# First tile scaled and turned for the second layers inside the expert stream, bias tiles flipped there too, stages joined at the stream's end and at the layer seam

**Trace summary.** One profiled execution on the slowest core, in us unless ns is written; L12 is line 12 of the kernel. 1 busy time (PEld: TensorE's weight loads), 2 busy tenths in 40 slices (PEclk: granted clock), 3 DMA queues, 4 the chain that ended last, 5 costly groups with the idle time before them and its releaser, 6 DMA issues. The chain is left out here.

```text
span 2726.7 us, 28955 instructions
## 1 busy us (share of the span) xinstructions
PE 2111.8 (77%) x10366; PEld 1091.1 (40%) x10366; DVE 1360.2 (50%) x3598; ACT 721.2 (26%) x2054; POOL 602.6 (22%) x530
## 2 busy tenths in 40 slices
PE   7987777666677786777684555559998998999897
PEld 5644423111233342343251111148464646755453
DVE  3143685666778456877458775430224322012432
ACT  0120233323344323353333333200132400022330
POOL 0000243334433333334334544400000000000000
PEclk9988899776788797888797877779999998999899
DMA  5354799999999999999999999964313043430331
GB/s 171 131 201 142 288 416 419 419 419 415 416 368 398 412 419 413 377 382 399 419 420 389 410 421 422 377 216 155 118 37 136 32 177 124 154 114 27 120 109 69
DMA packets 206695, 753.35 MB, mean 276 GB/s; under 512 B 23717, under 2 KB 66725, under 8 KB 140757
## 3 DMA queue, kind: packets, MB, share of 16 engines
q0 software_dynamic: 73728, 536.90, 48.1%
q1 hardware_dynamic: 111120, 195.35, 20.2%
q10 hardware_dynamic: 21704, 19.26, 2.4%
HBM read 750.34 MB, written 1.12 MB: 276 GB/s over the span
## 5 line engine op out<-in xcount | busy, mean ns | idle before, releaser
L1644 PE MATMUL psum<-expert_rows,coefs_on_diagonal 64*64 64x512 f32 x4096 | 684.0, 775 | 463.4 <-ACT coefs_on_diagonal L2008 461.6
L2207 POOL DMA_INDIRECT expert_rows<-in_peer_uv,expert_ids x512 | 597.7, 1167 | 1153.0 <-PE psum L1644 827.8
L1745 DVE SCALAR_TENSOR_TENSOR expert_rows<-expert_rows,x 128x1024 f32<-128x1024 f32 x512 | 626.6, 1225 | 405.7 <-DMA expert_rows<-in_peer_uv,expert_ids 395.7
L1644 PEld LDWEIGHTS psum<-expert_rows,coefs_on_diagonal 64*64 64x64 f32 x4096 | 145.6, 159 | 832.3 <-ACT coefs_on_diagonal L2008 644.6
L1998 ACT ACTIVATE gelu_dots<-dots 128x2 f32<-128x2 f32 x256 | 52.1, 204 | 928.5 <-DVE expert_rows L1745 928.3
L295 PE MATMUL psum<-xT,ring 128*128 128x256 f32 (+2 forms) x1088 | 243.1, 387 | 3.2 <-DVE bias_rows L635 2.1
L295 PEld LDWEIGHTS psum<-xT,ring 128*128 128x128 f32 (+2 forms) x1088 | 199.9, 184 | 47.6 <-issue 4.5
L496 PE MATMUL psum<-ring,xT 128*128 128x512 f32 (+2 forms) x448 | 217.6, 585 | 0.0
L2008 ACT ACTIVATE coefs_on_diagonal<-ident,coefs 128x128 f32<-128x128 f32 x512 | 177.4, 393 | 8.3
L295 PE MATMUL psum<-ring,xT 128*128 128x512 f32 (+1 forms) x384 | 160.8, 580 | 5.2 <-DVE num L1064 3.3
L1365 PEld LDWEIGHTS psum<-xT,ring 128*128 128x128 f32 x768 | 112.1, 201 | 87.9 <-issue 82.0
(11 more groups left out here) (439 smaller groups left out, 2184.7 us busy)
## 6 DMA issues: line engine op xcount, KB each, us to landing
ring<-in_w_in SPq DMA_DIRECT2D x64, 1024.0 KB
ring<-in_w_ada SPq DMA_DIRECT2D x24, 1024.0 KB
ring<-in_peer_w_q SPq DMA_DIRECT2D x24, 1024.0 KB
ring<-in_mlstm_w_in SPq DMA_DIRECT2D x16, 768.0 KB
ring<-in_rglru_w_in SPq DMA_DIRECT2D x16, 768.0 KB
expert_rows<-in_peer_uv,expert_ids POOLq DMA_INDIRECT x512
ring<-in_w_out_b SPq DMA_DIRECT2D x8, 1024.0 KB
ring<-in_w_o SPq DMA_DIRECT2D x8, 1024.0 KB
```

Of the source, the lines that this page charges most:

```text
L1644: last = pe.matmul(psum[64 * half:64 * half + 64, 2 * t + m, :], diag[tokens, n % DIAGS, tokens], rows[tokens, at_, D + half * 512:D + (ha ...
L1745: dve.scalar_tensor_tensor(out=rows[:, at_, 0:D], in0=rows[:, at_, 0:D], scalar=1.0, in1=x[:, n // TILE % NT, :], op0=ALU.mult, op1=ALU.mu ...
L2207: pool_.indirect_dma_start(out=rows[:, n % ROWS, :], out_offset=None, in_=table, in_offset=bass.IndirectOffsetOnAxis(ap=ids[:, at_:at_ + 1 ...
```

**Timings so far.**

| | before |
|---|---|
| median of 3 runs | 2718.08 us (2717.71 to 2725.05) |
| profiled execution | 2728.51 us, span 2726.7 us |
| PE busy | 2111.8 us, 77% of the span |
| DVE busy | 1360.2 us, 50% |
| ACT busy | 721.2 us, 26% |
| POOL busy | 602.6 us, 22% |
| DMA read | 750.34 MB, mean 276 GB/s |

**Computes.**

```python
def first_block(x, mem, ...):
    for i in range(DEPTH):
...
        ha = cross_attention(xq, mem, xattn_w_kv[i])
        mix = jnp.concatenate([hm, ha], axis=-1) @ w_out[i]
        x = layer_norm(DN_ALPHA * x + mix, ln1_g[i], ln1_b[i])
        y = peer_ffn(x, peer_w_q[i], peer_subkeys[i], peer_u[i], peer_v[i])
        x = layer_norm(DN_ALPHA * x + y, ln2_g[i], ln2_b[i])
    return x

# peer_ffn, for each of 256 tokens: 8 heads x 16 of 16384 experts
        eid = jnp.take_along_axis(cand_id.reshape(n, PEER_HEADS, PEER_TOPK * PEER_TOPK), fi, axis=-1)
        gw = jax.nn.softmax(fv, axis=-1)
        u = u_tab[eid]
        act = jax.nn.gelu(jnp.einsum('nhkd,nd->nhk', u, xb).astype(jnp.float32), approximate=False)
        coef = (gw * act).astype(x.dtype)
        return jnp.einsum('nhk,nhkd->nd', coef, v_tab[eid])

def rms_norm(x, g):
    xf = x.astype(jnp.float32)
    y = xf * lax.rsqrt(jnp.mean(xf * xf, axis=-1, keepdims=True) + EPS)
    return (y * g.astype(jnp.float32)).astype(x.dtype)

# dilated_attention_group: the bias of a head and group depends on the distance of query and key
    bias = bias_tab[t5_bucket(jnp.maximum(j, 0) * r)].astype(jnp.float32).transpose(2, 0, 1)
...
    s = jnp.where(valid[None, None, :, None], s + bias, NEG_INF)

def hybrid_layer(x, mod, norm_g, w_in, ...):
    shift, scale, gate = jnp.split(mod, 3, axis=-1)
    h = rms_norm(x, norm_g) * (1 + scale[:, None]) + shift[:, None]
    a_qkv, a_z, m_cq, m_ckv, m_kr, m_z, merge = jnp.split(h @ w_in, SPLIT_IDX, axis=-1)
    y_a = dilated_mixer(a_qkv, rel_bias) * jax.nn.silu(a_z)
    y_m = mla_mixer(m_cq, m_ckv, m_kr, q_norm_g, w_uq, kv_norm_g, w_ukv, cos, sin) * jax.nn.silu(m_z)
    g_a, g_m = jnp.split(jax.nn.sigmoid(merge), 2, axis=-1)
    merged = g_a * (y_a @ w_out_a) + g_m * (y_m @ w_out_b)
    return x + gate[:, None] * (merged @ w_o)

def second_block(x, c, positions, w_ada, b_ada, ...):
    c_act = jax.nn.silu(c)
    for l in range(DEPTH):
        mod = c_act @ w_ada[l] + b_ada[l]
        x = hybrid_layer(x, mod, ...)
    return rms_norm(x, final_norm_g)
```

**Modification.**

1. While the fourth expert tile is streamed (slots from `3 * TILE` on, TILE = 128), token tile 0 is already final. Its mean square, the inverse root, and the inverse on a diagonal are made there; one product of `x` with that diagonal scales and transposes at once (`rms_turn`), and VectorE writes `xT` with gain and shift as per-partition columns (`modulate`). The columns are loaded by six DMAs of 1,024 single numbers each (`load_mod_cols`).
2. The bias tiles are loaded there too, 8 loads of 384 rows of 1 KB in place of 16 loads, all issued by ScalarE in one go, and flipped one head every six slots with 2 products by TensorE and 2 copies by ScalarE. The narrower tile for the first queries is now read as a part of the wide one.
3. The stage of the stream has no end of its own: TensorE goes on to the products of v for tile 0, then turns tile 1, then makes those of v for tile 1, z, q and k. TensorE waits at the stream's end until VectorE has read the last sums from PSUM. The ring may take the new weights two slots earlier.
4. At the layer seam the out products are made tile by tile, tile 0 is scaled and turned after the first product of tile 1, and the stage goes on into the products of layer 1 in the same way.

```diff
+    def rms_mean_square(dve, t):
+        v = chains["vector"]
+        for half in range(2):
+            v(dve.bn_stats(rms_st[:, half, :], x[:, t, half * 512:(half + 1) * 512]))
+        v(dve.bn_aggr(rms_mv[:, :], rms_st[:, :, :].rearrange("p a b -> p (a b)")))
+        v(dve.scalar_tensor_tensor(out=rms_var[:, :], in0=rms_mv[:, 0:1], scalar=rms_mv[:, 0:1], in1=rms_mv[:, 1:2],
+                                   op0=ALU.mult, op1=ALU.add))
+        dve.tensor_scalar(rms_var[:, :], rms_var[:, :], RMS_EPS, None, ALU.add).then_inc(rms_ready.sem, 1)
+    def rms_root(act, j):
+        act.wait_ge(rms_ready.sem, j + 1)
+        act.activation(rms_sd[:, :], rms_var[:, :], ACT.Sqrt).then_inc(rms_rooted.sem, 1)
+    def rms_inverse(dve, j):
+        v = chains["vector"]
+        dve.wait_ge(rms_rooted.sem, j + 1)
+        v(dve.reciprocal(rms_sd[:, :], rms_sd[:, :]))
+        v(dve.tensor_tensor(rms_tmp[:, :], rms_sd[:, :], rms_sd[:, :], ALU.mult))
+        v(dve.tensor_tensor(rms_tmp[:, :], rms_tmp[:, :], rms_var[:, :], ALU.mult))
+        v(dve.tensor_scalar(rms_tmp[:, :], rms_tmp[:, :], -0.5, 1.5, ALU.mult, ALU.add))
+        dve.tensor_tensor(rms_sd[:, :], rms_sd[:, :], rms_tmp[:, :], ALU.mult).then_inc(rms_inverted.sem, 1)
+    def rms_on_diagonal(act, j):
+        act.wait_ge(rms_inverted.sem, j + 1)
+        if j:
+            act.wait_ge(h_ready.sem, j)
+        act.activation(rms_diag[:, :], ident[:, :], ACT.Copy, scale=rms_sd[:, :]).then_inc(rms_diagonal.sem, 1)
+    def rms_turn(pe, j, out, half):
+        t = j % NT
+        if half == 0:
+            pe.wait_ge(rms_diagonal.sem, j + 1)
+        for i in range(4):
+            kt = 4 * half + i
+            last = pe.matmul(out[:, i * P:(i + 1) * P], x[:, t, kt * P:(kt + 1) * P], rms_diag[:, :], start=True, stop=True)
+        return last
+    def modulate(dve, j, out, half):
+        layer, t = j // NT, j % NT
+        for i in range(4):
+            kt = 4 * half + i
+            last = dve.tensor_scalar(xT[:, kt, t * P:(t + 1) * P], out[:, i * P:(i + 1) * P],
+                                     mod_cols[:, layer, 0, kt:kt + 1], mod_cols[:, layer, 1, kt:kt + 1],
+                                     ALU.mult, ALU.add)
+        return last
+    def load_mod_cols(act):
+        act.wait_ge(mod_stored.sem, 16 * DEPTH)
+        with nc.allow_non_contiguous_dma("small parameters"):
+            for layer in range(DEPTH):
+                act.dma_start(mod_cols[:, layer, 0, :], a["norm_g_2"][layer].rearrange("(k p) -> p k", p=P))\
+                    .then_inc(mod_cols_in.sem, 16)
+                for i in range(2):
+                    act.dma_start(mod_cols[:, layer, 1 + i, :],
+                                  a["mod_scratch"][layer][i * D:(i + 1) * D].rearrange("(k p) -> p k", p=P))\
+                        .then_inc(mod_cols_in.sem, 16)
+    def mod_gains(dve):
+        dve.wait_ge(mod_cols_in.sem, 16 * 3 * DEPTH)
+        for layer in range(DEPTH):
+            chains["vector"](dve.scalar_tensor_tensor(
+                out=mod_cols[:, layer, 0, :], in0=mod_cols[:, layer, 2, :], scalar=1.0, in1=mod_cols[:, layer, 0, :],
+                op0=ALU.add, op1=ALU.mult))
...
+    bias = nc.alloc_sbuf_tensor_at("bias_tiles", [P, DA_H, DA_G * T], F32, offset=second_start)
+    skew_sem.claim(16 * DA_H)
+    def skew_loads(act):
+        scr = a["scratch"]
+        for h in range(DA_H):
+            src = bass.AP(scr.tensor, h * DA_G * SPAN, [[1, P], [SPAN, DA_G], [1, T]])
+            act.dma_start(bias[:, h, :], src).then_inc(skew_sem.sem, 16)
+    keep.update(bias=bias, skew_loads=skew_loads)
...
+            def flip(h):
+                pe.wait_ge(skew_sem.sem, 16 * DA_H)
+                for part, (c0, wide) in enumerate(((0, 512), (512, DA_G * T - 512))):
+                    name = ("flip", h, part)
+                    made(pe.matmul(take(name)[:, 0:wide], exchange[:, :], keep["bias"][:, h, c0:c0 + wide],
+                                   start=True, stop=True), name)
...
+                yield 3 * TILE + 26
+                for half in range(2):
+                    made(rms_turn(pe, 0, take(("hT", half)), half), ("hT", half))
+                for h in range(DA_H):
+                    yield 3 * TILE + 44 + 6 * h
+                    flip(h)
...
+            for name in last_on.values():
+                signal, count = read_at_bank[name]
+                pe.wait_ge(signal.sem, count)
+            pe.wait_ge(key_scores_read.sem, kr0 + C)
+            pe.wait_ge(sums_read.sem, len(tiles))
...
-                        v(dve.scalar_tensor_tensor(out=xh, in0=xh, scalar=ALPHA,
-                                                   in1=psum[64 * half:64 * half + 64, 2 * t + m, :],
-                                                   op0=ALU.mult, op1=ALU.add))
+                        ins = dve.scalar_tensor_tensor(out=xh, in0=xh, scalar=ALPHA,
+                                                       in1=psum[64 * half:64 * half + 64, 2 * t + m, :],
+                                                       op0=ALU.mult, op1=ALU.add)
+                        if half and m:
+                            ins.then_inc(sums_read.sem, 1)
+                            dve.wait_ge(sums_read.sem, k + 1)
+                        else:
+                            v(ins)
...
+                yield 3 * TILE + 16
+                mod_gains(dve)
+                rms_mean_square(dve, 0)
+                yield 3 * TILE + 20
+                rms_inverse(dve, 0)
+                for half in range(2):
+                    yield 3 * TILE + 30 + 2 * half
+                    ins = modulate(dve, 0, ready(("hT", half)), half)
+                    freed(ins, ("hT", half))
+                signal, count = read_at_bank[("hT", 1)]
+                dve.wait_ge(signal.sem, count)
+                dve.tensor_copy(rms_tmp[:, :], rms_tmp[:, :]).then_inc(h_ready.sem, 1)
...
+                yield 3 * TILE + 2
+                load_mod_cols(act)
...
+                yield 3 * TILE + 18
+                rms_root(act, 0)
+                yield 3 * TILE + 24
+                rms_on_diagonal(act, 0)
+                yield 3 * TILE + 26
+                signal, count = read_at_bank[("out", 1, 7)]
+                act.wait_ge(signal.sem, count)
+                keep["skew_loads"](act)
+                for h in range(DA_H):
+                    yield 3 * TILE + 46 + 6 * h
+                    for part, (c0, wide) in enumerate(((0, 512), (512, DA_G * T - 512))):
+                        name = ("flip", h, part)
+                        if part == 0:
+                            ready(("flip", h, 1))
+                        freed(act.copy(keep["bias"][:, h, c0:c0 + wide], ready(name)[:, 0:wide]), name)
...
-        stage(pool=pool, tensor=tensor, vector=vector, scalar=scalar)
-        weights.hold = (added.sem, ad0 + slots - 1)
...
+        keep["stream"] = dict(pool=pool, tensor=tensor, vector=vector, scalar=scalar)
+        weights.hold = (added.sem, ad0 + slots - 3)
...
-        rv, rs = rms_norm(lambda t: x[:, t, :], lambda t: h_tok[:, t, :], D, mod[:, 1, :], sq, ss)
-        def scalar(act):
-            if layer == 0:
-                keep["load_norm"](act)
-            rs(act)
-            if layer == 0:
-                keep["skew_loads"](act)
-            act.wait_ge(params_in.sem, need)
-        def vector(dve):
-            v = chains["vector"]
-            def gain():
-                dve.wait_ge(params_in.sem, need)
-                v(dve.scalar_tensor_tensor(out=mod[:, 1, :], in0=mod[:, 1, :], scalar=1.0, in1=normg[:, :],
-                                           op0=ALU.add, op1=ALU.mult))
-            rv(dve, gain)
-            for t in range(NT):
-                v(dve.tensor_tensor(h_tok[:, t, :], h_tok[:, t, :], mod[:, 0, :], ALU.add))
-        stage(vector=vector, scalar=scalar)
-        transpose_stage([(lambda t, c=c: h_tok[:, t, c * P:(c + 1) * P], xT[:, c, :]) for c in range(KD)])
...
+        rv_ = weights.add([(w, 0, P, KD)], 3072, 512, 3)
+        rz = weights.add([(w, 0, P, KD)], 4608, 512, 1)
         rq = weights.add([(w, 0, P, KD)], 0, 512, 3)
         rk = weights.add([(w, 0, P, KD)], 1536, 512, 3)
-        rv_ = weights.add([(w, 0, P, KD)], 3072, 512, 3)
-        rz = weights.add([(w, 0, P, KD)], 4608, 512, 1)
         x_k = lambda k: xT[:, k, :]
         four = [(0, 0, 0, P), (0, T, P, P), (1, 0, 2 * P, P), (1, T, 3 * P, P)]
+        before = keep.pop("stream") if layer == 0 else keep.pop("layer_end")
+        j0 = layer * NT
         def tensor(pe):
-            product(pe, [(rq, "features", x_k, four), (rk, "features", x_k, four), (rv_, "tokens", x_k, None),
-                         (rz, "tokens", x_k, None)])
+            before["tensor"](pe)
+            for t in range(NT):
+                if t:
+                    for half in range(2):
+                        rms_turn(pe, j0 + 1, psum[:, 6 + half, :], half).then_inc(rms_turned.sem, 1)
```

(112 more changed lines are left out.)

15 lines of the change are left out of this document (2 added, 13 removed).

**Forecast.** The prediction took DMA engines to bound the stream and TensorE the second layers. Gains of 54 us less costs of 23 us gave 31 us, so 2687 us, 8 times in 10 between 2668 and 2706.

**Outcome.** New time over old: 0.9883, so faster.

| | before | changed |
|---|---|---|
| median | 2719.11 us (2717.71 to 2725.05, 4 runs) | 2688.41 us (2685.59 to 2691.17, 4 runs) |
| ratio to before | 1 | 0.9883, 95% interval 0.9864 to 0.9901 |
| profiled execution | 2728.51 us, span 2726.7 us | 2687.56 us, span 2685.7 us |
| PE busy | 2111.8 us (77%) | 2084.0 us (78%) |
| ACT busy | 721.2 us (26%) | 730.7 us (27%) |

The kernel became 30.7 us faster. The two profiled executions lie 41.0 us apart, because that of the kernel before was 9 us above its median.

What follows compares the result with a forecast made beforehand.

Steps and rivals of the forecast that it cites:

- the largest term of the costs: In the stream: the added loads' packets, 28 us of all 16 engines at 48 ns each, taken as 20 us.
- the hold of ScalarE: In the stream: issuing eight bias loads holds ScalarE; eight row buffers hide most of it, 3 us are left.
- The stream's end: Between the stream's last sums and layer 0's first product: 37.2 us of TensorE waiting shrink, 29 us gained.
- The bias flip: In layer 0, from the end of the products to the last flip copy: of 17.9 us about 17 go.
- The layer seam: Between the layers: of nearly 16 us, two turns and a hand-off, 8.4 us, stay; 8 us gained.
- The loads in the stream: In the expert stream: added loads cost 20 us of packets on DMA engines and 3 us of ScalarE, 23 us.
- The strongest way to a slower kernel: In the full stream, fourteen issues each hold ScalarE 4 us, gathers stop: 56 us stall, about 2740 us; slower chance 0.05.

Runs made afterwards that it cites:

- run 9: Not a run number: the words are "a run 9 us above its median", the profiled run of the kernel before, no edit, 2728.51 us.

**Why the prediction was right.**

The prediction said 2687 us and the kernel took 2688.4 (2719.1 before). The main cause of the gain is that TensorE no longer waits at three places of the second layers: 56 us of waiting went. 21 us of it were given back in the expert stream, about half of that because ScalarE was held by its own DMA issues. With those issues spread out, and nothing else changed, the kernel took 2674.1 us (2688.7 for the changed kernel measured once more).

The mechanism that was forecast, waits of TensorE removed against DMA work added to a full stream, is what the traces show. That the number came within 2 us is in part luck: the largest term of the costs was twice too big, the hold of ScalarE was three to four times too small, and the two nearly cancel.

- **The stream's end, said to give 29 us.** Between VectorE's getting the last sums and the first product there were 37.2 us (1775.15 to 1812.34); now there are 4.1 us (1790.23 to 1794.28) and a later pause of 3.6 us for the turn of tile 1. That is 29.5 us. Overlapping the norm of tile 1 with the products of tile 0 is the smaller part: with tile 1 turned first, the stretch up to the first scores was 6.6 us longer. The remaining 23 us come from what no longer stands there. The prediction put most of the 37.2 us down to the 21.6 us in which ScalarE issued the skewed loads, and that reading was wrong: they ran from 1786.26 to 1807.85, but beside other work. In the kernel before:

```profile
1793.14 1.22 DVE L2321 SCALAR_TENSOR_TENSOR shift_and_scale<-shift_and_scale,norm_g 128x1024 f32<-128x1024 f32 x1 [6.92 <-DMA shift_and_scale<-modulation_scratch]
...
1798.03 2.48 DVE L2325 TENSOR_TENSOR h<-h,shift_and_scale 128x1024 f32<-128x1024 f32 x2
...
1808.10 3.67 PE L329 MATMUL psum<-ident,h 128*128 128x128 f32 x16 [33.00 <-ACTq L2587]
```

  VectorE's first part (sums, layer norm, squares) took 11.1 us, its wait for the modulation rows 6.9, the norm and modulation of both tiles 7.4, up to 1800.51. Only the 7.6 us from there to the first transpose were a wait for ScalarE's issues alone. The transposes and their copies took 4.2 us. All but the first part is gone, and of that 4.1 us are left as a wait. Whether the loads also made the modulation rows land later is not shown. That the ring may take the weights two slots earlier was not tried alone either.
- **The bias flip, said to give 17 us.** From the end of the products to the first reading of scores there were 19.1 us (1952.5 to 1971.6) and are now 1.9 us (1939.0 to 1940.96): 17.2 us. Only 10.3 us of that are hiding, as the kernel with the new flip put back behind the products showed; the other 7 us come from the new form of the flip, two pieces per head in place of three and over eight banks. 5.2 us of them are the products themselves (15.7 us before, 10.6 us in that kernel); the rest is not taken apart. The flips cost the stream no more than 0.9 us.
- **The layer seam, said to give 8 us.** The 16.4 us between the last product of layer 0 and the first of layer 1 became 1.9 and 3.8 us for two turns: 10.7 us. The term was 2.7 us too small, because a turn was taken at 3.7 us of TensorE and takes 1.95 to 2.05 us: the 3.68 us for 16 steps that I took the price from were run at a granted clock of 0.50, behind 12.2 us without a product, and the 16 steps of a turn now come right behind products and run at 1.00. The hand-off behind a turn, taken at 1 us, is 1.8 us: VectorE needs 2.64 us for its eight writes of `xT`.
- **The loads in the stream, said to cost 23 us.** The last expert tile became 21.0 us longer (322.2 to 343.2 us). The size was right and its parts were not. The prediction had 20 us for packets in the DMA engines and 3 us for ScalarE. With every load moved away from its burst, the same packets moved and nothing else touched, the last tile took 329.2 us, 14.0 us less. The six loads of single numbers then stood ahead of the tile and cost 2.2 us or more there, so the bursts as such cost 9.2 to 11.8 us. 7.0 us are left in the tile, near the 7.5 us that the bias tiles' 3.1 MB would take at 420 GB/s (an estimate), but not isolated from the other new work there. So the 20 us of packets are some 9 to 12 us, because the mean price of a packet, 48 ns, is too much for a single number. The step that was most wrong is the 3 us for ScalarE. The prediction priced the hold of the eight bias loads alone, with none for the six loads of the columns, and took most of it as hidden by eight row buffers: each burst held ScalarE for 19 us, the row buffers kept the DMA engines busy for some 12 us of the first, and then they fell to 172, 6 and 106 GB/s.
- **The strongest way to a slower kernel**, that the holds stop the gathers for 56 us, was the right mechanism at about a fifth of its size. It had 4 us for each of fourteen issues; they took 19 us in each burst, of which 5 to 8 us of the first and some 4 us of the second were lost to the stream.

Why a burst of loads of single numbers holds ScalarE is shown in part. Issued alone, a load takes 0.37 to 0.39 us of ScalarE, be it 1,024 single numbers or 384 rows of 1 KB; in the burst of six one took 14.35 us, and one load of 1,024 single numbers needs 24 to 28.9 us to land while gathers run. With 128 rows of 32 bytes per load in place of 1,024 numbers, the six issues took 2.8 us together. So the hold of that burst goes when the loads stand apart, and also when they are few packets. That it waits for earlier loads to drain fits both, but what holds the engine no run here shows. The Trainium skill, in "DMA: Bandwidth & Descriptors", section "Queues, rings and completion order", says that each DMA engine takes turns between its queues packet by packet. By that rule a load of many small packets waits for packets of the gathers in between. The trace agrees as far as it goes: a load of 4 KB in 1,024 packets took 24 to 28.9 us to land beside gathers of 8 KB rows, but 2.7 to 18.3 us in the burst, for much of which the gathers had stopped, and six such loads cost the stream no more than 2.2 to 4.8 us together. The turns themselves no trace here shows.

Of the 41.0 us between the two profiled spans, the ledger is 29.5 and 17.2 us less 1.0 us (45.7 us from last sums to first scores), 10.7 us at the seam, 21.0 us back in the stream, and 5.9 us of lead ahead of the last expert tile, which came with no change of code there; these make 41.3 us, and other stretches take 0.3 us back. Without the lead the ledger gives 35.4 us, 4.7 us more than the 30.7 us between the medians (33.5 us for the repetition of the changed kernel). There is only one trace of the kernel before, of a run 9 us above its median, and chance is of that size: from the first product of layer 1 to the end, which no experiment touched, the changed kernel and its variants took 447.4 to 451.4 us. Single terms of the ledger are good to a few us.

**What to carry to other kernels.**

A DMA issue on an engine that also feeds the critical loop is cheap one at a time and dear in a burst: place small loads singly, each behind a unit of that engine's own work, or as few packets as the layout allows. Depth of buffering says how long such a hold stays free: here eight rows of 2.5 us each, less those being worked on, hid over half of 19 us. And what is put into a bandwidth-bound stream is still paid, about 7 us here with 3.1 MB of loads and the work beside them, even where the engines that use it have time to spare.

**What the hardware showed unexpectedly.**

- The same issue of a load took 0.37 to 0.39 us alone and up to 14.35 us in a burst of six; of the bias loads one took 7.5 us in a burst of eight.
- Keeping TensorE at work changes the price of what comes next. Windows of the changed kernel (stretch, its length, busy time of PE, PEld, DVE, ACT, POOL, granted clock, DMA share, GB/s), over the turn at the seam, the first products at the stream's end in two parts, and the first products at the seam:

```profile
2226.10:2228.00 1.90, 1.90 (x18) 1.90 (x18) 1.72 (x4) 0.00 (x0) 0.00 (x0) 1.00 0.40 55
...
1794.30:1799.90 5.60, 5.60 (x7) 2.47 (x8) 5.25 (x12) 0.20 (x1) 0.00 (x0) 0.50 1.05 409
1799.90:1817.70 17.80, 17.80 (x42) 7.79 (x41) 1.38 (x9) 1.77 (x4) 0.00 (x0) 1.00 0.07 28
2234.80:2255.30 20.50, 20.50 (x49) 9.08 (x48) 4.15 (x12) 1.77 (x4) 0.00 (x0) 1.00 0.29 102
```

  Behind the wait at the stream's end the clock stood at the lower level, 1.2 GHz, for 5.6 us before it rose to 2.4 GHz, and the 48 steps took 23.66 us; at the seam, with products right ahead of them, the same 48 steps took 20.76 us, all at 2.4 GHz. The 2.9 us between them were not collected at the stream's end. In the kernel before, the 16 transposes at the seam came behind 12.2 us without a product and ran at 1.2 GHz in 3.68 us; a turn of 16 steps behind products takes 1.95 us. So a wait ahead goes with the lower level and its price, but how long a wait it takes was not tried. At the stream's end the wait was only 4.1 us and followed a tile in which TensorE kept waiting for coefficients between the pairs, at a mean granted clock of 0.76.
